# First norm's weight splits in halves, a later key loan and gate row, one modulated tile in two on VectorE, other pauses in retention

## What was changed

Five things change. In the first norm the two halves of a split stand apart in the order of steps: ACT's half (`split1`) one pair ahead of DVE's (`split2`), and the transposes of the input stand elsewhere; five chunks are split there as before. The region GK0 is lent to the ring at the second group's query block in place of the second `z` block, eight chunks later. The transfer of the gate row (`gate`) stands at the block `wi` in place of directly behind the norm. In the norms of the last two layers DVE writes the scaled and shifted second tile of each pair, which ACT wrote before; ACT keeps the three other results of the pair. Retention pauses three steps in place of one after its fourth phase, and four in place of five after its fifth.

```diff
-    "sparse": (1, 1, 1, 4, 3, 1), "rot": (0, 1), "retain": (3, 2, 2, 1, 5, 1, 1), "glu": (0, 1, 1),
+    "sparse": (1, 1, 1, 4, 3, 1), "rot": (0, 1), "retain": (3, 2, 2, 3, 4, 1, 1), "glu": (0, 1, 1),
...
+    def split_half(j, half):
+
+        if half == 1:
+            assert chunks[j][0] == "w" and j == at_split[0] and next_split() == j
+            wslot[j], wheld[j] = w1_free.pop(0)
+            wslot[j].users.append(j)
+            at_split[0] += 1
+        steps.append((f"split{half}", j))
...
+        tiles = [Job("xpose0" if j < 2 else "xpose", 0, j) for j in range(4)]
+        job = Job("norm", 0)
...
-        transposed(0)
+        transposed(0, 1)
         inline("rstd", 0)
-        ensure(0)
-        transposed(1)
+        transposed(0, 2)
+        phase(job, 0)
         inline("loads")
-        job = Job("norm", 0)
-        for seg in range(10):
+        split_half(0, 1)
+        split_half(1, 1)
+        for seg in range(1, 10):
+            if seg <= 5:
+                split_half(seg - 1, 2)
             phase(job, seg)
-            if seg in (0, 2):
-                transposed(2 + seg // 2)
-            if seg in (1, 3, 5, 7):
-                ensure(1 + seg // 2)
+            if seg <= 3:
+                split_half(seg + 1, 1)
+            if seg in (2, 3, 5):
+                transposed({2: 1, 3: 2, 5: 3}[seg])
...
-            add(W1, c0 + 512 * blk, 512, KT, "CM", "h0", "conv", (kind, blk))
+            add(W1, c0 + 512 * blk, 512, KT, "CM", "h0", "conv", (kind, blk),
+                [lend_gk0] if blk and kind == "q" else None)
...
-                   [lend_gk0] if blk else [lambda: [enqueue(queue, [Job("rest"), Job("gdn", bt)]) for bt in range(2)]])
+                   None if blk else [lambda: [enqueue(queue, [Job("rest"), Job("gdn", bt)]) for bt in range(2)]])
...
-            inline("gate", L)
...
-        add(WIN, 3392, 16, KT, "TM", h, "wi", (L,))
+        add(WIN, 3392, 16, KT, "TM", h, "wi", (L,), [lambda: inline("gate", L)])
...
-                    for kk in range(2):
-                        c = k + kk
-                        fn(hhi[:, c, :], s_[:, 256 * kk:256 * kk + 256], ACT.Identity, bias=shp[:, c:c + 1], scale=gsp[:, c:c + 1])
-                        q = fn(s_[:, 256 * kk:256 * kk + 256], s_[:, 256 * kk:256 * kk + 256], ACT.Identity,
-                               bias=modcm[:, n - 2, c:c + 1], scale=gsc[:, c:c + 1])
-                    q.then_inc(*norm_act.step("hi", n, k))
+                    a = s_[:, 0:256]
+                    first(hhi[:, k + 1, :], s_[:, 256:512])
+                    fn(hhi[:, k, :], a, ACT.Identity, bias=shp[:, k:k + 1], scale=gsp[:, k:k + 1])
+                    fn(a, a, ACT.Identity, bias=modcm[:, n - 2, k:k + 1], scale=gsc[:, k:k + 1]).then_inc(*norm_act.step("hi", n, k))
...
-                    q = tt(pair(s_), hh[:, k:k + 2, :], mid(bc, 2), MUL)
+                    tt(pair(s_), hh[:, k:k + 2, :], mid(bc, 2), MUL).then_inc(*norm_dve.step("over", n, k))
+                    e.wait_ge(*norm_dve.after("over", n, k))
+                    o = s_[:, 256:512]
+                    q = ts(o, o, gsc[:, k + 1:k + 2], MUL, modcm[:, n - 2, k + 1:k + 2], ADD)
```

More of the change, by code:

```diff
@@ L636, in first_norm, with transposed @@
     def first_norm():
[L637 to L640, removed]
+        def transposed(j, *segs):
+            for seg in segs or (1, 2):
+                phase(tiles[j], seg)
+        tiles = [Job("xpose0" if j < 2 else "xpose", 0, j) for j in range(4)]
+        job = Job("norm", 0)
         inline("ahead")
@@ L1825, in scalar_program @@
         for what, *a in steps:
-            if what == "split":
+            if what in ("split", "split1"):
                 split(*a)
@@ L2426, in vector_program @@
         for what, *a in steps:
-            if what == "split":
+            if what in ("split", "split2"):
                 split(*a)
```

## The computation

```python
def first_block(x, ...):
    h = rms_norm(x, ln1[l])
    proj = h @ w_in[l]
    y_a = gated_deltanet(qkv_a, ...) @ w_branch_a[l]
    y_b = moba_attention(q_b, k_b, v_b) @ w_branch_b[l]
    merged = sigmoid(gate_a) * y_a + sigmoid(gate_b) * y_b
    x = x + merged @ w_out[l]
    h = rms_norm(x, ln2[l])
    u = causal_dwconv(h @ w_up[l], ffn_conv[l], ffn_conv_bias[l])
    x = x + (silu(u_gate) * u_val) @ w_down[l]
    return rms_norm(x, final_norm)

def second_block(x, c, ...):
    c_act = silu(c)
    for l in range(2):
        shift, scale, gate = split(c_act @ w_mod[l] + b_mod[l], 3)
        h = rmsnorm(x, norm_gain[l]) * (1.0 + scale) + shift
        proj = h @ w_in[l]
        # sparse attention (y_a) and retention (y_b), each gated by silu
        x = x + gate * (concatenate([y_a, y_b]) @ w_out[l])
    return x
```

## Where the time went without the edit

| | before |
|---|---|
| time, median of 3 runs | 2057.06 us (2053.32 to 2065.49) |
| the profiled execution, its time | 2055.09 us |
| span of its profile | 2053.0 us |
| PE busy | 1909.6 us (93%) |
| DVE busy | 1729.3 us (84%) |
| ACT busy | 1249.8 us (61%) |
| DMA, mean | 262 GB/s |

### One profiled run, no edit

One profiled execution on the slowest core, in us unless ns is written; L12 is line 12 of the kernel. 1 busy time (PEld: TensorE's weight loads), 2 busy tenths in 40 slices (PEclk: granted clock), 3 DMA queues, 4 the chain that ended last, 5 costly groups with the idle time before them and its releaser, 6 DMA issues. The chain is left out here.

```text
span 2053.0 us, 34026 instructions
## 1 busy us (share of the span) xinstructions
PE 1909.6 (93%) x13292; PEld 1777.1 (87%) x13292; DVE 1729.3 (84%) x2232; ACT 1249.8 (61%) x1931; POOL 219.3 (11%) x144
## 2 busy tenths in 40 slices
PE   5999989999999988999999997999989879999898
PEld 5789879999998888899989976998888669988887
DVE  5886968877998899989998987789879876898796
ACT  5566645744666665565666668456756574567673
POOL 0000031041110012310000000223100002132000
PEclk8998999999999999999999998999999989999999
DMA  6786667767999786788889877768779867686885
GB/s 235 219 284 207 214 219 233 256 216 263 309 353 357 231 277 201 268 296 304 295 305 339 307 270 210 255 207 285 236 245 324 316 205 239 210 274 221 271 305 203
DMA packets 270763, 536.87 MB, mean 262 GB/s; under 512 B 31880, under 2 KB 40973, under 8 KB 269581
## 3 DMA queue, kind: packets, MB, share of 16 engines
q1 hardware_dynamic: 270317, 532.62, 77.5%
q10 hardware_dynamic: 288, 2.10, 0.3%
HBM read 532.55 MB, written 2.10 MB: 260 GB/s over the span
## 5 line engine op out<-in xcount | busy, mean ns | idle before, releaser
L150 PE MATMUL ps<-hh_r,w 128*128 128x256 f32 x3384 | 857.5, 293 | 46.2 <-DVE ring_r L1841 28.4
L150 PEld LDWEIGHTS ps<-hh_r,w 128*128 128x128 f32 x3384 | 666.6, 197 | 60.3 <-DVE ring_r L1841 36.1
L150 PE MATMUL ps<-hlo,ring_r 128*128 128x256 f32 x2856 | 714.2, 289 | 0.0
L1841 DVE SCALAR_TENSOR_TENSOR ring_r<-ring,w 128x1024 fp32r<-128x1024 f32 (+1 forms) x455 | 562.6, 1251 | 141.8 <-ACT w L1392 139.6
L1392 ACT ACTIVATE w<-ring 128x1024 fp32r<-128x1024 f32 (+1 forms) x455 | 471.1, 1051 | 220.2 <-PE ps L150 82.6
L150 PEld LDWEIGHTS ps<-hlo,ring_r 128*128 128x128 f32 x2856 | 565.9, 198 | 1.1 <-issue 0.7
L150 PE MATMUL ps<-hlo,AR_r 128*128 128x256 f32 x1064 | 258.8, 283 | 0.0
L1841 DVE SCALAR_TENSOR_TENSOR AR_r<-AR,w 128x1024 fp32r<-128x1024 f32 x167 | 208.9, 1262 | 37.8 <-ACT w L1392 37.0
L150 PE MATMUL ps<-w,AR_r 128*128 128x512 f32 x584 | 234.7, 402 | 4.9 <-DVE AR_r L1841 4.7
L1392 ACT ACTIVATE w<-AR 128x1024 fp32r<-128x1024 f32 x167 | 173.9, 1055 | 69.4 <-PE ps L150 26.7
L150 PEld LDWEIGHTS ps<-hlo,AR_r 128*128 128x128 f32 x1064 | 205.6, 193 | 0.6 <-issue 0.5
(11 more groups left out here) (212 smaller groups left out, 2689.9 us busy)
## 6 DMA issues: line engine op xcount, KB each, us to landing
ring<-in_w_in SPq DMA_DIRECT2D x294, 512.0 KB, 5.0
ring<-in_w_mod SPq DMA_DIRECT2D x124, 512.0 KB, 5.5
ring<-in_w_up SPq DMA_DIRECT2D x113, 512.0 KB, 5.4
AR<-in_w_in SPq DMA_DIRECT2D x75, 512.0 KB, 5.4
ring<-in_w_out SPq DMA_DIRECT2D x65, 512.0 KB, 6.1
AR<-in_w_up SPq DMA_DIRECT2D x63, 512.0 KB, 5.5
ring<-in_w_down SPq DMA_DIRECT2D x62, 512.0 KB, 5.8
AR<-in_w_mod SPq DMA_DIRECT2D x56, 512.0 KB, 5.7
```

Of the source, the lines that this page charges most:

```text
L150: return e.matmul(o, l, x, start=start, stop=stop, skip_group_check=True)
L1841: return e.scalar_tensor_tensor(o, a, s, b, op0, op1)
```

## A guess before measuring

The prediction took PE, busy for 93% of the span, to bound the kernel. Terms of 7 (key loan), 4 (first norm), 5 (last norms), 1 (gate row) and 0 (retention) summed to 17 us off 2057: 2040 us, range 2026 to 2053.

## On the chip

The kernel now needs 1.7% less time.

The changed kernel took 2027.62 us (median of 4 runs, 2019.75 to 2029.64) beside 2059.23 us for the kernel before. The ratio is 0.9832, 95% interval 0.9812 to 0.9853, which is 35 us of 2059 (30 to 39), where 17 were forecast. The time lies in the range that was given, near its lower end; the gain is twice the forecast one.

What follows compares the result with a forecast made beforehand.

Steps and rivals of the forecast that it cites:

- PE bounds the kernel, so the gain is its idle time where the change acts: Whole kernel: PE is busy for 93% of the span, so only its idle time in the few touched stretches can be won.
- The first norm is worth 4 us: First norm, 35 to 45 us: PE idles 4 us as DVE's split halves wait for ACT's; staggering them wins 4 us.
- Retention's pauses do nothing: Retention: the changed pauses were forecast to gain nothing.
- The key loan is worth 7 us: Key loan, 250 to 270 us: lending eight chunks later removes most of SP's 17.7 us queue wait, 7 us.
- The modulated norms give 2.5 us each, the gate row 1: Last two layers' norms: ACT loses one operation per pair, DVE's round then limits, 5 us in all; later gate row, 1 us.
- The way to the slower side: Loan's wait moves behind the next block, DVE stretches pairs beyond 1.98 us: some 11 us lost, 2068 us; slower, chance 0.05.

## Review

### Why the forecast was half of the gain

The main cause of the measured outcome: nearly 24 of the 35 us come from two parts. One is the first norm, where ScalarE's half of each weight split now stands one pair of tiles ahead of VectorE's half (13 us when made alone, 9 to 17). The other is retention's pauses, which make each of its jobs one step longer (10.5 us alone, 6 to 14). Four microseconds were forecast for the first and nothing for the second. The tile on VectorE with the later gate row gave 9 us alone, the later loan of the key region 5 us; the four sum to 38 us, within the interval of the whole (30 to 39).

- *PE bounds the kernel, so the gain is its idle time where the change acts.* Half right. PE's idle time was the right place to look: in the two profiled executions it fell from 143.4 to 124.3 us, 19.1 of the 25.2 us by which these differ. But the clock counts too: where PE had stood, products ran at 1.2 GHz in place of 2.4. In the first norm of the kernel before, the granted clock was 0.50 from 41 to 47 us, behind a stop of 3.5 us; in the kernel after, that stop is gone and PE is busy from 30 to 46 us at a clock of 1.00. Cut at the same chunk, PE idled 4.0 us less and the stretch became 10.1 us shorter; its mean granted clock rose from 0.79 to 0.92.
- *The first norm is worth 4 us.* The mechanism was right: VectorE's half of a split no longer waits for ScalarE's half just ahead of it (five such waits, 7.0 us in all, before; none after), and the first product hardly starts earlier (24.8 us after, 25.2 us before). The size was wrong, because the sum left out the clock: 13 us alone.
- *Retention's pauses do nothing.* This step failed outright: the term was put at nothing without a reason. PE waited 19.0 us there for the second products, at the kernel's two retentions together, and that stood in the trace of before. What helps was found by crossing the two effects of the pauses. With each job one step longer and nothing else, the kernel was 9.7 us faster, and these waits were 8.0 us; with the normalisation one step later and the length as before, the time did not change (ratio 1.0000, 0.9985 to 1.0015). A part of the reason shows in the traces: at three of PE's four long waits the longer job moves one pair's mask products out from behind a split that ScalarE delayed by the other pair's root and its table load. VectorE's waits for these splits come to 3.8 us, so the rest of the gain stays open; it goes with the later place of the mask products against the weight stream, which was not tested apart.
- *The key loan is worth 7 us.* Right in kind, and in size within the noise. The wait of 17.7 us in SP's queue went and did not come back at another place, and PE idles 2 us there in place of 8; alone the part gave 5.1 us (2 to 8).
- *The modulated norms give 2.5 us each, the gate row 1.* The mechanism was right: VectorE's round of 1.65 us does set the pace in place of ScalarE's 1.98 us, which is 2.6 us over eight pairs. The tile and the row together gave 9 us alone (6 to 12) against 6 forecast; they were not told apart, and the lower end of that interval is the forecast.
- *The way to the slower side: the loan's wait only moves, and VectorE's round becomes longer than ScalarE's was.* Neither half of it came: the wait did not move behind the next block, and the round stayed below 1.98 us.

So by the medians the largest term of the forecast, the loan, gave the least of the four parts, and the term set to zero gave the second most, though its interval (6 to 14) overlaps with that of the tile and the row (6 to 12).

### What to carry to other kernels

A stop of PE costs more than its length when the products behind it run at half clock: take a stretch from chunk to chunk and read idle time and granted clock together. A change of a schedule's pauses has to be read in its own stretch, by what stands in the engines' orders ahead of the operation that PE waits for; a wait of VectorE for a split can hide a table load on ScalarE two steps back (in one place here a 2.31 us wait hid a load of 1.28 us). And where one edit has two effects, runs that have one each tell more than a run that has both.

### What the runs showed of the hardware

In the modulated norms of the changed kernel ScalarE's copy of 256 columns with an immediate scale took 0.41 us on average, the same with a scale and a bias from memory 0.59 us, so the tile for which ScalarE kept only the copy also became cheaper. The Trainium skill, "ScalarE: Activation LUTs", section "What ACT_TABLE_LOAD costs", puts such an instruction at 186 ns and 0.833 ns a column, with some 93 ns more for each operand from memory; an estimate by that page is 0.40 and 0.59 us, and the trace agrees.

PE's clock fell to half in places without a stop of PE in front of them too. In the changed kernel it was 0.86 from 300 to 310 us, with PE busy for all of 295 to 310 us; in the kernel before it was full through 310 to 350 us. Such places differ from one execution to the next, so a lead read from two traces, as the 8 us at the key loan, and a median of several runs can differ by some microseconds. Why the clock falls there stays open.
